# A state-space scan in a block kernel: exponents from 16-bit products, scores multiplied from PSUM on VectorE

## Chip, cores and metric

One Trainium2 chip, 8 cores. Each core runs the same program on one batch row (4096 tokens, width 1024); nothing passes between the cores. The metric is the device time of the slowest core in microseconds.

## What is computed

One block of three sublayers on float32 activations: SwiGLU feed-forward, hybrid mixer (pooling branch and state-space branch), SwiGLU feed-forward, each with an adaptive norm and a gate, then a final norm. The change is inside the scan of the mixer:

```
a = (dt * A)                      # per token and head, 24 heads in 4 groups of 6
a_cs = cumsum(a)                  # inside a chunk
scores = einsum('bclgn,bcmgn->bcglm', Cc, Bc)
M = scores[:, :, :, None] * jnp.exp(segsum(a))     # segsum[l, m] = a_cs[l] - a_cs[m], -inf above the diagonal
y_diag = einsum('bcgrlm,bcmgrp->bclgrp', M, xd)    # xd = xs * dt
states = einsum('bcmgn,bcmgrp->bcgrpn', Bc, xd * decay_states)
y_off  = einsum('bclgn,bcgrpn->bclgrp', Cc, prev) * exp(a_cs)
```

The kernel does it in chunks of 128 tokens, with tokens m on the partitions and l along the row.

## The kernel before

The 4096 tokens go through in 8 tiles of 512 (t = 0 to 7). One list of steps (`plan_steps`) gives the order of the work; each engine walks that list and issues its own part of every step, so each engine is a strict queue in that order, tied to the others by semaphores. A tile passes through: the first feed-forward, the input projection of the mixer (z, convolution channels, pooling), the scan, the output projection `mo`, the second feed-forward.

The scan of a tile has 16 items, i = 0 to 15: 4 chunks times 4 head groups of 6 heads. It is laid into slots (`ssd_slot`), three slots for each item. In each slot one step of a feed-forward is queued first: for tiles 0 to 6 the first feed-forward of tile t+1, for tile 7 the second feed-forward of tile 6. A feed-forward step is `a` (even slots 0 to 42), `b` (odd slots 1 to 43) or `o` (slots from 44 on), and is 8 (or 6) matmuls of 128x512 in bf16 on TensorE, line 884 for a and b, line 910 for o. During every scan the SiLU between a and b is made on ScalarE by exp, ln (lines 1083, 1085, in the a step) and exp (line 1093, in the b step), and VectorE then multiplies twice (lines 1294, 1298). I call slots 0 to 43 the a/b part and the slots from 44 on the o part. After its feed-forward step a slot has, for n = 3i, 3i+1, 3i+2, in this order:

- n = 3i: `yd` of item i-2 (TensorE: six products of the masked matrix MTt with xd; VectorE line 1417 adds to yt), ScalarE's square `sq2` of item i-3 (line 1196), `s1` of item i-1 (TensorE: exponent of heads 3 to 5, line 976, then `yo`, line 985; ScalarE exp, line 1182; GpSimd: first half of MTt, line 1509, and state decay, line 1516), `rh` of item i (VectorE line 1372: writes the 128x768 float32 operand of the exponent products, `av` times the triangle `tri`).
- n = 3i+1: `yn` of item i-3 (ScalarE), `ya` of item i-2 (GpSimd 1528), `st` of item i-1 (TensorE line 994; VectorE line 1404; GpSimd second half of MTt, line 1522), `T` of item i (TensorE line 964: the scores, 128x128 in PSUM bank 4).
- n = 3i+2: `ym` of item i-2 (GpSimd), `sta` of item i-1 (VectorE adds to the state, line 1411; ScalarE casts it, line 1188), `s0` of item i (TensorE: exponent of heads 0 to 2, line 971; ScalarE exp, line 1177; VectorE: scores times triangle into `smk`, line 1383, then xd, line 1387, and xdd, line 1392; GpSimd: yt, line 1498).

The exponent products are float32 matmuls: `ustr` (strictly lower ones, 128x128) as weights, 384 columns of `ex` streamed. Banks of PSUM are fixed in the scan: T in 4, s0 in 3, s1 in 7, yo in 6, and `st` and `yd` share 5; before it writes a bank, TensorE waits for the last reader (`bank_free`). So `yd` of an item waits until `sta` of that item has read bank 5.

Ahead of the scan the steps `d0` to `d3` make dt, `av` (= dt*A), the running sums and the decays of the tile (96 columns). In tiles 1 to 6 the last part of this lies beside the second feed-forward's output product of tile t-1; in tiles 0 and 7 it lies among the convolution steps, directly ahead of the scan.

Of the kernel before, what the change touches and what calls it, by code (L numbers as in the profile page):

```python
# [28 lines left out]
ITEM_STEPS = (("rh", 0), ("T", 1), ("s0", 2), ("s1", 3), ("st", 4), ("sta", 5), ("yd", 6), ("ya", 7), ("ym", 8),  # L29
# [86 lines left out]
def plan_steps():  # L116
# [16 lines left out]
    for t in range(NT):  # L133
# [3 lines left out]
        if t == 0:  # L137
            for n, g in enumerate(groups):
                L += g
                if 1 <= n < 9:  # L140
                    L.append(("sq", 1, 0, n - 1))
                if n == 10:
                    L.append(("nm", 1, 0))
                if 12 <= n < 20:
                    L.append(("nh", 1, 0, n - 12))
                if n in (29, 31, 33, 35):
                    L.append(dts[n // 2 - 14])
        elif t == NT - 1:
            nhs = norm_apply(t - 1, 2)
            for n, g in enumerate(groups):  # L150
# [5 lines left out]
                if n in (24, 26, 28, 30):  # L156
                    L.append(dts[n // 2 - 12])
        else:
# [98 lines left out]
class Plan:  # L257


    def __init__(self):  # L260
# [55 lines left out]
        for s in steps:  # L316
# [5 lines left out]
            elif k in ("up", "cv", "z", "pl", "nm", "d0", "d2") or (k == "mo" and s[3] == 0):  # L322
# [36 lines left out]
def build_program():  # L359
# [21 lines left out]
    cst_d = dram_in("cst", [128, 576])  # L381
# [30 lines left out]
    with ExitStack() as st:  # L412
# [11 lines left out]
        cst = sb("cst", [128, 576], F32)  # L424
        identf = cst[:, 0:128]
        tri = cst[:, 128:256]
        ustr = cst[:, 256:384]
        ones = cst[:, 384:512]
        invcnt = cst[:, 512:576]
# [4 lines left out]
        gs = sb("gs", [128, 3, 8], F32)  # L434
        gatec = sb("gatec", [128, 3, 8], F32)
# [8 lines left out]
        p16 = sb("p16", [128, 16], F32)  # L444
        rstdy = sb("rstdy", [128, T], F32)
        ss = sb("ss", [128, 4], F32)
        rs = sb("rs", [128, 4], F32)
        sc_f = sb("sc_f", [128, 8], F32)
# [13 lines left out]
        rstd = sb("rstd", [128, T], F32)  # L462
        state = sb("state", [128, NH, 64], F32)
        state_bf = sb("state_bf", [128, NH, 64], BF16)
        dtc = sb("dtc", [128, 8, MT * NH], F32)

        mix = sb("mix", [128, 6216], F32)
# [7 lines left out]
        smk = [mix[:, 2304 + 128 * i:2304 + 128 * (i + 1)] for i in range(2)]  # L475
# [4 lines left out]
        yn = [mix[:, o:o + 192].bitcast(BF16) for o in (2560, 2752, 5760, 5952)]  # L480
# [12 lines left out]
        wp_f, dtw_f = xbc_f[:, 0:512], xbc_f[:, 512:704]  # L493
        fg_fm = vecs2[:, 92:100]
        dtr, dtv, av, csv, dec_out, cdec, dst_, dts = [dtc[:, i, :] for i in range(8)]
# [29 lines left out]
        d_misc = sig("misc", range(11), 16)  # L525
# [29 lines left out]
        p_cs = sig("p_cs", K("d2"))  # L555
        p_T = sig("p_T", K("T"))
# [56 lines left out]
        v_rh = sig("v_rh", K("rh"))  # L613
        v_smk = sig("v_smk", K("s0"))
        v_xd = sig("v_xd", K("s0"))
        v_xdd = sig("v_xdd", K("s0"))
# [13 lines left out]
        g_M0 = sig("g_M0", K("s1"))  # L630
        g_cd = sig("g_cd", K("s1"))
        g_M1 = sig("g_M1", K("st"))
# [61 lines left out]
        def sp_prog(e):  # L694
# [37 lines left out]
            def sp_xt(s):  # L732
# [3 lines left out]
                if before[0] >= 0:  # L736
                    e.wait_ge(v_xdd.sem, v_xdd[before])
# [14 lines left out]
            def sp_yT(s):  # L752
# [5 lines left out]
                                      in_=yn[g]).then_inc(d_yT[g].sem, 16)  # L758
# [4 lines left out]
            e.dma_start(out=cst[:], in_=cst_d).then_inc(d_misc.sem, 16)  # L763
# [29 lines left out]
        def pe_prog(e):  # L793
# [13 lines left out]
            def bank_free(key):  # L807
# [31 lines left out]
                elif k == "d2":  # L839
                    e.wait_ge(v_dst.sem, v_dst[a])  # L840
                elif k == "T":
                    e.wait_ge(v_smk.sem, v_smk[a])
# [11 lines left out]
            def pe_setup():  # L854
                e.wait_ge(d_misc.sem, d_misc[10])
# [101 lines left out]

            def pe_T(s):
# [8 lines left out]
            def pe_s0(s):  # L967
                _, t, i = s
                e.wait_ge(v_rh.sem, v_rh[t, i])
                bank_free(s)  # L970
                e.matmul(bank(s, 384), lhsT=ustr, rhs=flat(ex[i % 2][:, 0:3, :]), start=True, stop=True).then_inc(p_s0.sem, 1)  # L971

            def pe_s1(s):
                _, t, i = s
                bank_free(s)
# [624 lines left out]
```

## Time and profile before

| | |
|---|---|
| runs (us) | 3637.84, 3659.25, 3347.6; median 3637.84 |
| profiled execution | 3355.85 us, span 3354.3 us on its slowest core |
| spans of the 8 cores | 3325.4 to 3354.3 us, mean granted clock 0.959 to 0.964 |
| TensorE busy | 2949.9 us (88%) |
| VectorE, ScalarE, GpSimd busy | 54%, 46%, 42% |
| chain that ended last | TensorE 66%, DMA 9%, VectorE 7%, issue 7%, ScalarE 6% |

The profiled execution is of the same kind as the run of 3347.6; the other two shown are of another kind, 8 to 9% longer. Only executions of the first kind are compared here.

In the rows, PE is TensorE, PEld its weight loads, DVE VectorE, ACT ScalarE, POOL GpSimd. A matmul's shown duration has a tail of pipeline behind its streaming; what a matmul costs its queue is the time from its start to the start of the next.

### The profile page before, as it was taken

Reading aid. Unit: us, or ns where it says so; the run is one execution under the profiler, and the core shown is the slowest. Engines: PE = TensorE matmul, PEld = TensorE weight load, DVE = VectorE, ACT = ScalarE, POOL = GpSimd, SP = SyncE. Lnnn points to the kernel's source line nnn. Section 1 sums busy time; section 2 is a strip of 40 time slices with the busy share of each in tenths; the row PEclk is TensorE's granted clock in tenths of the full one; section 3 lists DMA queues with packets and bytes.
Section 4 is the critical chain, followed back from the end, with each engine's and each line's share of the span. In section 5 each row is a group of like instructions: output and inputs, shape, how many; then the busy total and the mean of one; then the engine's idle time right before and its main releaser. Section 6 shows DMA issues by size and latency. Waiting matters only on the chain.

```text
span 3354.3 us, 55580 instructions; the slowest of 8 cores (3325.4 to 3354.3 us)
## 1 busy us (share of the span) xinstructions
PE 2949.9 (88%) x14139; PEld 1354.2 (40%) x14404; DVE 1818.6 (54%) x2689; ACT 1530.4 (46%) x3167; POOL 1405.6 (42%) x1418
## 2 busy tenths in 40 slices
PE   1558678798899999999999999999999999979988
PEld 0223234343444444444444444444444444434433
DVE  3232689455583538535682638445672648467422
ACT  2223465243464536445563536445553546366421
POOL 2123457332583227522482228521671238427511
PEclk9778889998999999999999999999999999989999
DMA  9998788859644555445444645544554545534334
GB/s 268 281 295 253 237 215 223 257 194 317 204 134 151 177 160 145 142 165 161 135 135 142 197 149 137 152 167 152 144 143 143 187 137 142 159 111 125 119 114 136
DMA packets 387076, 587.49 MB, mean 175 GB/s; under 512 B 142194, under 2 KB 274006, under 8 KB 386774
## 3 DMA queue, kind: packets, MB, share of 16 engines
q1 hardware_dynamic: 376614, 566.77, 56.1%
q10 hardware_dynamic: 10160, 17.15, 1.8%
q8 instruction: 133, 2.18, 0.3%
q14 instruction: 169, 1.38, 0.2%
HBM read 489.45 MB, written 65.01 MB: 165 GB/s over the span
## 4 chain that ended last, share of the span: by engine, by line
PE 66%; DMA 9%; DVE 7%; issue 7%; ACT 6%; SPq 3%; POOL 1%; DVEq 0%; ACTq 0%; POOLq 0%
PE PS L884 34%; PE PS L910 16%; PE PS L1018 6%; PE PS L934 4%; PE PS L976 3%; DVE sb_mix L1329 2%; DMA sb_xT<-ffn_in 2%; DMA sb_xT<-ffn_out 1%; PE PS L971 1%; DVE sb_th L1294 1%; DMA sb_stg<-w_ada 1%; ACT sb_th L1093 1%; DMA sb_stg<-ffn_in 1%; SPq L708 1%; ACT sb_th L1083 1%
## 5 line engine op out<-in xcount | busy, mean ns | idle before, releaser
L884 PE MATMUL PS<-sb_hTf,sb_ringF 128*128 128x512 bf16 x5488 | 1326.0, 386 | 154.5 <-DVE sb_th L1294 83.0
L884 PEld LDWEIGHTS PS<-sb_hTf,sb_ringF 128*128 128x128 bf16 x5632 | 549.6, 99 | 850.7 <-issue 261.3
L910 PE MATMUL PS<-sb_gT,sb_ringF 128*128 128x512 bf16 x2753 | 623.5, 381 | 13.2 <-DVE sb_ringF L1256 4.9
L1459 POOL TENSOR_TENSOR sb_acc<-sb_acc,sb_sqb 128x512 f32<-128x512 f32 x224 | 287.5, 1283 | 777.3 <-ACT sb_sqb L1069 768.8
L1329 DVE SCALAR_TENSOR_TENSOR sb_mix<-sb_mix,sb_vecs 128x512 f32<-128x512 f32 x480 | 400.7, 839 | 147.4 <-ACT sb_mix L1137 113.5
L1298 DVE TENSOR_TENSOR sb_gT<-sb_th,PS 128x512 bf16<-128x512 f32 x352 | 241.3, 685 | 343.9 <-PE PS L884 304.0
L910 PEld LDWEIGHTS PS<-sb_gT,sb_ringF 128*128 128x128 bf16 x2816 | 275.1, 98 | 344.6 <-issue 30.9
L884 PE MATMUL PS<-sb_mix,sb_ringM 128*128 128x512 bf16 x1495 | 366.7, 388 | 28.5 <-ACT sb_mix L1131 18.9
L1069 ACT ACTIVATE sb_sqb<-sb_xT 128x512 f32<-128x512 f32 x224 | 137.9, 624 | 389.0 <-DVE sb_xT L1308 314.1
L1308 DVE SCALAR_TENSOR_TENSOR sb_xT<-PS,sb_gatec,sb_xT 128x512 f32<-128x512 f32 x128 | 95.9, 749 | 334.5 <-PE PS L910 334.3
L1083 ACT ACTIVATE sb_th<-PS 128x512 f32<-128x512 f32 x198 | 117.8, 595 | 272.2 <-PE PS L884 271.4
L884 PEld LDWEIGHTS PS<-sb_mix,sb_ringM 128*128 128x128 bf16 x1536 | 152.1, 100 | 218.5 <-issue 47.6
L934 PE MATMUL PS<-sb_ringM,sb_mix 128*128 128x512 bf16 x768 | 191.4, 406 | 43.4 <-ACT sb_sz L1147 25.5
L1509 POOL TENSOR_TENSOR sb_mix<-sb_mix 128x384 bf16<-128x384 f32 x128 | 146.0, 1141 | 176.5 <-ACT sb_mix L1177 176.2
L1464 POOL COPY sb_halo<-sb_mix 128x3 f32<-128x3 f32 x160 | 42.7, 271 | 407.5 <-ACT sb_mix L1137 407.5
L1294 DVE TENSOR_TENSOR sb_th<-sb_th,PS 128x512 f32<-128x512 f32 x198 | 135.3, 683 | 122.6 <-ACT sb_th L1093 121.4
L1087 ACT ACTIVATE sb_th<-PS 128x512 f32<-128x512 f32 x154 | 91.7, 595 | 240.7 <-PE PS L884 240.6
L1287 DVE SCALAR_TENSOR_TENSOR sb_th<-sb_xT,sb_gs,sb_rstd 128x512 f32<-128x512 f32 x192 | 146.8, 791 | 92.3 <-ACT sb_rstd L1102 66.9
L1018 PE MATMUL PS<-sb_xbc,sb_ringM 128*128 128x512 bf16 x768 | 178.7, 381 | 2.3 <-DVE sb_ringM L1247 2.0
L1128 ACT COPY sb_mix<-PS 128x512 f32<-128x512 f32 x160 | 93.4, 584 | 157.1 <-PE PS L884 148.6
L1528 POOL TENSOR_TENSOR sb_mix<-sb_mix 128x384 f32<-128x384 f32 x128 | 155.2, 1213 | 23.4 <-DVE sb_mix L1417 23.4
L1372 DVE TENSOR_TENSOR sb_mix<-sb_dtc,sb_cst 128x768 f32<-128x768 f32 x128 | 161.9, 1265 | 0.0
(130 smaller groups left out, 3716.5 us busy)
## 6 DMA issues: line engine op xcount, KB each, us to landing
sb_ringF<-scr_a SPq DMA_DIRECT2D x154, 512.0 KB, 4.4
sb_ringF<-scr_b SPq DMA_DIRECT2D x154, 512.0 KB, 4.1
sb_ringF<-scr_o SPq DMA_DIRECT2D x112, 512.0 KB, 4.3
sb_ringM<-scr_cv SPq DMA_DIRECT2D x70, 512.0 KB, 4.3
sb_xT<-ffn_in SPq DMA_DIRECT2D x58, 512.0 KB, 10.5
sb_ringM<-scr_mo SPq DMA_DIRECT2D x56, 512.0 KB, 3.8
sb_xT<-w_ada SPq DMA_DIRECT2D x44, 512.0 KB, 7.6
sb_ringF<-scr_o SPq DMA_DIRECT2D x56, 384.0 KB, 3.4
```

Source lines behind the costliest of these rows:

```text
L884: mm = e.matmul(bank(s), lhsT=wview(r, u)[:, kc, q * 128:(q + 1) * 128], rhs=h[:, kc, :], start=(kc == 0), stop=(kc == 7))
L910: mm = e.matmul(bank(first), lhsT=wview("F", u)[:, kk, (dc % 2) * 128:(dc % 2 + 1) * 128], rhs=gT[:, k, :], start=(k == 0), stop=(k == NJ ...
L934: mm = e.matmul(bank(s).rearrange("p (a b) -> p a b", a=2), lhsT=hTm[:, kc, m * 128:(m + 1) * 128], rhs=ring["M"][:, n:n + 2, kc, :], star ...
L1018: mm = e.matmul(bank(first).rearrange("p (m l) -> p m l", m=MT), lhsT=wview("M", u)[:, kk, (dc % 2) * 128:(dc % 2 + 1) * 128], rhs=rhs, st ...
L1083: e.activation(out=th[:, j % 2, :], in_=bank(s), func=AF.Exp, scale=-1.0).then_inc(a_e.sem, 1)
L1287: e.scalar_tensor_tensor(out=th[:, kc % 2, :], in0=xT[:, t % 3, kc, :], scalar=gs[:, n, kc:kc + 1], in1=rstd[:], op0=ALU.mult, op1=ALU.mul ...
L1294: e.tensor_tensor(out=th[:, j % 2, :], in0=th[:, j % 2, :], in1=bank(("a", t, f, j)), op=ALU.mult).then_inc(v_w.sem, 1)
L1298: e.tensor_tensor(out=gT[:, j, :], in0=th[:, j % 2, :], in1=bank(s), op=ALU.mult).then_inc(v_g.sem, 1)
L1329: e.scalar_tensor_tensor(out=cacc[n % 2], in0=raw[n % 2][:, k:k + 512], scalar=convw_fm[:, k, cc:cc + 1], in1=cacc[n % 2], op0=ALU.mult, o ...
L1372: e.tensor_tensor(out=ex[i % 2], in0=hd(av, i).unsqueeze(2).broadcast_to([128, 6, 128]), in1=tri.unsqueeze(1).broadcast_to([128, 6, 128]), ...
L1459: e.tensor_tensor(out=acc[:], in0=acc[:], in1=sqb[:, P.sq_n[t, n, kc] % 2, :], op=ALU.add).then_inc(g_acc.sem, 1)
L1528: e.tensor_tensor(out=yt[i % 3], in0=yt[i % 3], in1=t1[i % 2], op=ALU.add).then_inc(g_ya.sem, 1)
```

## The change

- The exponent a_cs[l] - a_cs[m] is no longer a float32 product of `ustr` with `av*tri`. A new step `d4` (two halves, j = 0, 1, each 8 of the 16 items) makes the running sums of all heads on the rows of PSUM: 8 float32 products of 36 weight columns and 128 streamed columns, to partitions 0 to 35 and 64 to 99 in turn. VectorE splits the sums with six operations of 128x512 into three bf16 pieces whose sum is exact, and makes from them `csL` and `csR`. For each pair of items VectorE spreads `csR` over three heads twice (`rhs_half`, 128x384 bf16; steps `rh` and `T` of the even items), in place of one 128x768 float32 operation for each item.
- `s0` and `s1` are each two bf16 products of 384 columns that add in PSUM: `csL` (36 rows) with the spread `csR`, and the identity with `below` (-1e9 under the diagonal in place of a mask on the scores).
- `smk` and its operation are gone. The scores are multiplied into MTt by VectorE straight from PSUM, one 128x768 operation in step `st`, in place of two 128x384 operations on GpSimd. The bank of T is now free only when this is done, and `T` of an item moves from slot 3i+1 to slot 3i+2, behind `s0`.
- xdd moves from VectorE to GpSimd.
- `yn` goes to the place of `sz` that was read, so ScalarE's `sq2` no longer waits for a transpose. The constants are loaded by five DMAs in place of one; other buffers share memory.

```diff
-ITEM_STEPS = (("rh", 0), ("T", 1), ("s0", 2), ...
+ITEM_STEPS = (("rh", 0), ("T", 2), ("s0", 2), ...
@@ plan_steps: t == 0
-                if n in (29, 31, 33, 35):
-                    L.append(dts[n // 2 - 14])
+                if n in (27, 29, 31, 33):
+                    L.append(dts[n // 2 - 13])
+            L += [("d4", t, 0), ("d4", t, 1)]
@@ t == NT - 1
+            L += [("d4", t, 0), ("d4", t, 1)]
@@ other tiles
+            for n in range(2):
+                extra.setdefault((64 if t == 1 else 54) + 2 * n, []).append(("d4", t, n))
@@ bank_free
                 elif k == "T":
-                    e.wait_ge(v_smk.sem, v_smk[a])
+                    e.wait_ge(v_M.sem, v_M[a])
@@ TensorE
+            def pe_d4(s):
+                _, t, j = s
+                e.wait_ge(v_avx.sem, v_avx[t,])
+                bank_free(s)
+                for c in range(8):
+                    p0 = 64 * (c % 2)
+                    mm = e.matmul(bank(s)[p0:p0 + 36, (c // 2) * 128:(c // 2 + 1) * 128],
+                                  lhsT=avx[j][:, c, :, :, :].rearrange("p s h k -> p (s h k)"), rhs=tri, start=True, stop=True)
+                mm.then_inc(p_cst.sem, 1)
             def pe_s0(s):
-                e.wait_ge(v_rh.sem, v_rh[t, i])
+                e.wait_ge(v_rh.sem, v_rh[t, i - i % 2, 0])
                 bank_free(s)
-                e.matmul(bank(s, 384), lhsT=ustr, rhs=flat(ex[i % 2][:, 0:3, :]), start=True, stop=True).then_inc(p_s0.sem, 1)
+                r = slice(64 * (i % 2), 64 * (i % 2) + 36)
+                e.matmul(bank(s, 384), lhsT=csL[r, i // 2, :], rhs=flat(rhsB[r, 0:3, :]), start=True, stop=False)
+                e.matmul(bank(s, 384)..., lhsT=ident[:], rhs=below[:]...broadcast_to([128, 3, 128]),
+                         start=False, stop=True).then_inc(p_s0.sem, 1)
             def pe_yd(s):
-                e.wait_ge(g_M1.sem, g_M1[t, i])
+                e.wait_ge(v_M.sem, v_M[t, i])
@@ VectorE
+            def dve_d4(s):
+                e.wait_ge(p_cst.sem, p_cst[t, j])
+                e.tensor_copy(out=lt, in_=bank(s)).then_inc(v_sp.sem, 1)
+                e.wait_ge(v_sp.sem, v_sp[t, j, 0])
+                e.scalar_tensor_tensor(out=rstdy[:], in0=lt, scalar=not_lead, in1=bank(s), ...)
+                e.wait_ge(v_sp.sem, v_sp[t, j, 1])
+                e.tensor_copy(out=lt, in_=rstdy[:]).then_inc(v_sp.sem, 1)
+                e.wait_ge(v_sp.sem, v_sp[t, j, 2])
+                e.scalar_tensor_tensor(out=rstdy[:], in0=lt, scalar=last_piece, in1=rstdy[:], ...)
+                e.wait_ge(v_sp.sem, v_sp[t, j, 3])
+                e.tensor_scalar(out=rt, in0=rstdy[:], scalar1=side_r, scalar2=side_l, ...).then_inc(v_cs.sem, 1)
+                e.tensor_scalar(out=lt, in0=rstdy[:], scalar1=neg_side_l, scalar2=side_r, ...).then_inc(v_cs.sem, 1)
+            def rhs_half(t, i, hf):
+                e.tensor_tensor(out=rhsB[:, 3 * hf:3 * hf + 3, :], in0=csR[:, i // 2, :].unsqueeze(1).broadcast_to([128, 3, 128]),
+                                in1=bmask[:, 3 * hf:3 * hf + 3].unsqueeze(2).broadcast_to([128, 3, 128]), ...)
             def dve_st(s):
+                e.wait_ge(a_e1.sem, a_e1[t, i])
+                e.wait_ge(p_T.sem, p_T[t, i])
+                e.tensor_tensor(out=MTt[i % 2], in0=ex[i % 2], in1=bank(("T", t, i), 128).unsqueeze(1).broadcast_to([128, 6, 128]),
+                                op=ALU.mult).then_inc(v_M.sem, 1)
@@ GpSimd
             def pool_s0(s):
+                e.tensor_tensor(out=xdd[i % 2], in0=p6(xs_tok(i)), in1=bc6(hd(dts, i)), op=ALU.mult).then_inc(g_xdd.sem, 1)
             def pool_s1(s):
-                e.tensor_tensor(out=MTt[i % 2][:, 0:3, :], in0=ex[i % 2][:, 0:3, :], in1=smb, op=ALU.mult).then_inc(g_M0.sem, 1)
-            def pool_st(s):
-                e.tensor_tensor(out=MTt[i % 2][:, 3:6, :], in0=ex[i % 2][:, 3:6, :], in1=smb, op=ALU.mult).then_inc(g_M1.sem, 1)
```

## Rows read from the trace of the kernel before

**Rows 1.** The page: span, and busy time of each engine with its share.

```profile
span 3354.3 us, 55580 instructions; the slowest of 8 cores (3325.4 to 3354.3 us)
PE 2949.9 (88%) x14139; PEld 1354.2 (40%) x14404; DVE 1818.6 (54%) x2689; ACT 1530.4 (46%) x3167; POOL 1405.6 (42%) x1418
```

**Rows 2.** Stage's us, busy us by engine, clock: tile 2's a/b part; output product.

```profile
1269.00:1370.00 101.00, 94.72 (x474) 45.18 (x482) 88.46 (x136) 66.51 (x157) 81.69 (x76) 1.00 0.50 131
1230.00:1256.00 26.00, 25.84 (x120) 11.77 (x121) 7.83 (x11) 7.21 (x15) 7.74 (x6) 1.00 0.44 142
```

**Rows 3.** Groups by line: busy us, mean ns, idle before and its releaser.

```profile
L1372 DVE TENSOR_TENSOR sb_mix<-sb_dtc,sb_cst 128x768 f32<-128x768 f32 x128 | 161.9, 1265 | 0.0
...
L1308 DVE SCALAR_TENSOR_TENSOR sb_xT<-PS,sb_gatec,sb_xT 128x512 f32<-128x512 f32 x128 | 95.9, 749 | 334.5 <-PE PS L910 334.3
```

**Rows 4.** Timeline of tile 2's scan, TensorE: start, us, what.

```profile
1303.24 0.34 PE L1002 MATMUL PS<-sb_mix 128*128 128x64 bf16 x6 [1.01 <-DVE sb_state L1411]
...
1303.41 0.89 PE L976 MATMUL PS<-sb_mix,sb_cst 128*128 128x384 f32 x2
...
1304.14 0.33 PE L985 MATMUL PS<-sb_state_bf,sb_xbc 128*128 128x384 bf16 x1
...
1304.30 1.89 PE L884 MATMUL PS<-sb_hTf,sb_ringF 128*128 128x512 bf16 x8
...
1306.03 0.33 PE L994 MATMUL PS<-sb_mix,sb_xtok 128*128 128x384 bf16 x1
...
1306.24 1.89 PE L884 MATMUL PS<-sb_hTf,sb_ringF 128*128 128x512 bf16 x8
...
1307.97 0.81 PE L971 MATMUL PS<-sb_mix,sb_cst 128*128 128x384 f32 x2
...
1308.62 1.89 PE L884 MATMUL PS<-sb_hTf,sb_ringF 128*128 128x512 bf16 x7
...
1311.41 1.89 PE L884 MATMUL PS<-sb_hTf,sb_ringF 128*128 128x512 bf16 x8
```

**Rows 5.** The same stretch of the timeline, VectorE and ScalarE.

```profile
1302.55 0.55 DVE L1411 TENSOR_TENSOR sb_state<-sb_state,PS 128x384 f32<-128x384 f32 x1
...
1304.04 0.59 ACT L1083 ACTIVATE sb_th<-PS 128x512 f32<-128x512 f32 x1
...
1306.13 0.62 ACT L1093 ACTIVATE sb_th<-sb_th 128x512 f32<-128x512 f32 x1
...
1306.85 0.69 DVE L1294 TENSOR_TENSOR sb_th<-sb_th,PS 128x512 f32<-128x512 f32 x1 [0.63 <-ACT sb_th L1093]
...
1308.31 0.55 DVE L1404 TENSOR_TENSOR sb_mix<-PS,sb_dtc 128x384 f32<-128x384 f32 x1
...
1313.45 0.60 ACT L1083 ACTIVATE sb_th<-PS 128x512 f32<-128x512 f32 x1 [1.45 <-PE PS L884]
...
1318.31 0.55 DVE L1411 TENSOR_TENSOR sb_state<-sb_state,PS 128x384 f32<-128x384 f32 x1
```

**Rows 6.** What `yd` (line 1002) waited for, whole span: us, times.

```profile
  DVE sb_state L1411: 34.9, 45
  POOL sb_mix L1522: 13.7, 8
```

**Rows 7.** Timeline ahead of tile 2's scan: the float32 products of `d2`.

```profile
1228.81 0.36 PE L955 MATMUL PS<-sb_dtc,sb_cst 128*128 128x96 f32 x2
...
1229.00 0.39 PE L956 MATMUL PS<-sb_dtc,sb_cst 128*128 128x96 f32 x2
...
1229.22 2.11 PE L910 MATMUL PS<-sb_gT,sb_ringF 128*128 128x512 bf16 x9
```

**Rows 8.** Timeline where tile 7's scan begins.

```profile
3019.34 0.95 DVE L1372 TENSOR_TENSOR sb_mix<-sb_dtc,sb_cst 128x768 f32<-128x768 f32 x1
...
3023.60 0.69 DVE L1294 TENSOR_TENSOR sb_th<-sb_th,PS 128x512 f32<-128x512 f32 x1 [3.31 <-ACT sb_th L1093]
```

**Rows 9.** First of the eleven loads that the SP queue issues at the start, of constants.

```profile
1.07 0.41 SPq L763 DMA_DIRECT2D sb_cst<-cst  x1
```

More of the change, by code:

```diff
@@ L522, in build_program @@
         K = P.keys
-        d_misc = sig("misc", range(11), 16)
+        d_misc = sig("misc", range(15), 16)
         d_w = sig("w", range(3), 16)
@@ L612, in build_program @@
         v_dts = sig("v_dts", K("d3"))
-        v_rh = sig("v_rh", K("rh"))
-        v_smk = sig("v_smk", K("s0"))
+        v_avx = sig("v_avx", K("d1"))
+        v_sp = sig("v_sp", [k + (i,) for k in K("d4") for i in range(4)])
+        v_cs = sig("v_cs", [k + (i,) for k in K("d4") for i in range(2)])
+        v_rh = sig("v_rh", [k + (i,) for k in K("rh") if k[1] % 2 == 0 for i in range(2)])
+        v_M = sig("v_M", K("st"))
         v_xd = sig("v_xd", K("s0"))
-        v_xdd = sig("v_xdd", K("s0"))
         v_t1 = sig("v_t1", K("st"))
@@ L736, in sp_xt @@
                 if before[0] >= 0:
-                    e.wait_ge(v_xdd.sem, v_xdd[before])
+                    e.wait_ge(v_xd.sem, v_xd[before])
                     e.wait_ge(g_xsD.sem, g_xsD[before])
@@ L1354, in dve_d1 @@
                                 op=ALU.mult).then_inc(v_av.sem, 1)
+                e.wait_ge(v_av.sem, v_av[s[1:]])
+                for j in range(2):
+                    for side in range(2):
+                        op = e.tensor_copy(out=avx[j][:, :, side, :, :], in_=av[:, 48 * j:48 * j + 48].rearrange("p (c h) -> p c h", c=8)
+                                           .unsqueeze(3).broadcast_to([128, 8, 6, 3]))
+                op.then_inc(v_avx.sem, 1)
             def dve_d2(s):
@@ L1375, in dve_s0, with dve_T @@
+                rhs_half(t, i, 0)
+            def dve_T(s):
+                _, t, i = s
+                if i % 2:
+                    return
+                if i > 0:
+                    e.wait_ge(p_s1.sem, p_s1[t, i - 1])
+                rhs_half(t, i, 1)
             def dve_s0(s):
@@ L1377, in dve_s0 @@
                 px = p6(xs_tok(i))
-                e.wait_ge(p_T.sem, p_T[t, i])
-                if i >= 2:
-                    e.wait_ge(g_M1.sem, g_M1[t, i - 2])
-                else:
-                    e.wait_ge(g_halo.sem, g_halo[t, 19])
-                e.tensor_tensor(out=smk[i % 2], in0=bank(("T", t, i), 128), in1=tri, op=ALU.mult).then_inc(v_smk.sem, 1)
                 if i >= 2:
@@ L1555, in make_consts @@
 def make_consts():
-    cst = np.zeros((128, 576), np.float32)
+    cst = np.zeros((128, 587), np.float32)
     cst[:, 0:128] = np.eye(128, dtype=np.float32)
@@ L1559, in make_consts @@
     cst[:, 128:256] = (k[:, None] <= k[None, :]).astype(np.float32)
-    cst[:, 256:384] = (k[:, None] > k[None, :]).astype(np.float32)
-    cst[:, 384:512] = 1.0
+    cst[:, 256:384] = 1.0
     tt = np.arange(16)
     for gi, w in enumerate((2, 4, 8, 16)):
-        cst[:, 512 + gi * 16:512 + (gi + 1) * 16] = (1.0 / np.minimum(tt + 1, w)).astype(np.float32)[None, :]
+        cst[:, 384 + gi * 16:384 + (gi + 1) * 16] = (1.0 / np.minimum(tt + 1, w)).astype(np.float32)[None, :]
+    for r in range(128):
+        if r % 64 < 36:
+            side, head, piece = (r % 64) // 18, (r % 18 if r < 64 else (r - 64) % 18) // 3, (r % 64) % 3
+            cst[r, 448 + head] = 1.0
+            cst[r, 454] = -1.0 if piece >= 1 else 0.0
+            cst[r, 455] = -1.0 if piece == 2 else 0.0
+            cst[r, 456] = 1.0 if side == 0 else 0.0
+            cst[r, 457] = 1.0 if side == 1 else 0.0
+            cst[r, 458] = -1.0 if side == 1 else 0.0
+    cst[:, 459:587] = np.where(k[:, None] > k[None, :], -1e9, 0.0).astype(np.float32)
     return cst
```

150 lines of the change are left out of this document (86 added, 64 removed).

## The prediction

> **What bounds the kernel now.** I read the page first: TensorE is busy 88% of the span, no other engine over 54% [rows 1]. Then the busy time by stage, which says more. Beside the output product TensorE has no gap. In the a/b part of a scan it works 94.72 of 101 us, but VectorE works 88.46 of the same 101 [rows 2], so there two engines are nearly full and the question is what ties them. The clock granted is 1.00 in both stretches, so a matmul has its full speed and nothing is to be won or lost by the clock there.
>
> The timeline of the scan gives the tie. The pattern repeats every two items (six slots, three a and three b). At one point of it TensorE reaches `yd` and waits 1.01 us for VectorE's `sta`, line 1411, because both use bank 5; it is one of 45 such waits [rows 4, 6]. `sta` itself came late because it is queued behind the two multiplications of a b step, and these wait for ScalarE. So one closed loop runs through three engines: `sta` starts at 1302.55, the next `sta` in the same place starts at 1318.31, so its length is 15.76 us [rows 5]. In it are: `sta` to `yd` start 0.69; TensorE without a gap from 1303.24 through the a step that starts 1311.41, to ScalarE's exp of that step at 1313.45: 10.21 together; and from there, by ScalarE's three passes and VectorE's multiplications, 4.86 to `sta` [rows 4, 5]. The sum is 15.76. A faster product counts only if it is on this loop, and only until another loop is longer.
>
> **The exponent products.** The two float32 products take the queue 0.65 us for `s0` (1307.97 to 1308.62) and 0.73 for `s1` (1303.41 to 1304.14). A bf16 product of 384 columns takes 0.16 (1304.14 to 1304.30) [rows 4]. Two of these in place of each: 0.33. So `s0` gives 0.32 and `s1` 0.40, and the mask product is half of what is left. That a product with 36 rows costs as one with 128 I take from the columns being the same; the bounds are 0.16 for it and, if the array must run empty whenever it goes between 36 and 128 rows, 0.17 more at each such change, the tail by which a shown product (0.33) exceeds its cost in the queue (0.16) [rows 4]. Each `s` step has two such changes. I take 0 for the change, as the rows show neighbouring products of unlike width with no gap, and keep 0.17 for the range.
>
> Here a rule speaks against the change. The Trainium skill, TensorEngine Tiling (Array Packing), Key Properties, says that to go from one tiling of the array to another drains it. No row of TensorE named here has a tile other than 128*128, so no run shows it yet; by the rule every `s0` and `s1` pays twice, and its size would have to come from the trace afterwards.
>
> **What is late next.** Were nothing else changed, the loop would lose twice the 0.40 of `s1` and once the 0.32 of `s0`: 15.76 - 1.12 = 14.64 us. But `T` now waits for the multiplication M of the item before, and M stands in VectorE's queue in `st`, behind the b step of that slot for every second item (slot 3i+1 is odd for even i). Queued behind `T` on TensorE is the next feed-forward step, and with it everything. I follow it in the rows: `sta` starts 1302.55, ScalarE reaches the exp of the a step at 1304.04 (it first casts the state, which waits for `sta`), the b step's exp at 1306.13, VectorE multiplies from 1306.85 and is free for `st` at 1308.31 [rows 5]. M starts there. Its duration is shown by no row; a VectorE operation from SBUF and PSUM takes 0.55 for 384 columns [rows 5] and 0.75 for 512 [rows 3], so about 1.1 to 1.6 ns a column more, and I take 0.96 for 768 (bounds 0.95, the shortest row of 768 columns [rows 8], and 1.27, the mean of line 1372 [rows 3]). M ends 1309.27, plus the 0.14 that TensorE needed after `sta` (1303.10 to 1303.24): `T` starts 1309.41. TensorE without this wait would be there at 1303.24 + 0.17 (yd) + 0.33 (s1) + 0.16 (yo) + 1.73 (b step) + 0.16 (st) + 1.73 (a step) + 0.33 (s0), that is 1307.85, each from the starts of the rows [rows 4] with the new s0 and s1. So it waits 1.56 us.
>
> The new loop: `sta` to `T` 6.86; `T` itself 0.05 (`st` and `T` together are the 0.21 us from line 994 to the next step [rows 4], less 0.16); then b step 1.73, yd, s1, yo 0.66, a step 1.73, to the end of the a step: 11.04; to ScalarE's exp 0.3; the unchanged stretch 4.86. Sum 16.2 us, against 15.76: the pair of items becomes 0.44 us longer, though TensorE has 1.12 less to do on it. There are 7 such waits in a tile (items 2, 4 to 14) and 8 tiles: 56 x 0.44 = +25 us. VectorE's relief (`smk`, xdd and most of `rh`, which was 1.27 us for each item [rows 3]) and GpSimd's do not count here: VectorE is idle ahead of line 1294, waiting for ScalarE [rows 5].
>
> In the o part ScalarE and VectorE are slack and TensorE is the limit. Four `s` steps of a tile fall there: 2 x 0.32 + 2 x 0.40 = 1.44 us, 8 tiles: -12 us. At the end of each scan `yd` waits for GpSimd's half of MTt, 13.7 us in 8 waits [rows 6]; M on VectorE is done two slots earlier: -14 us.
>
> **The new step d4.** On TensorE it is 16 float32 products of 128 columns for each tile. The nearest rows are the float32 products of 96 columns of `d2`: 0.19 and 0.22 us from start to start [rows 7], so 0.27 at 128 columns, 4.4 us a tile. In tiles 1 to 6 it stands in the gapless output product [rows 2] and counts in full: 6 x 4.4 = +26 us. Bounds: half of it if the products to partitions 0 and 64 run side by side, 13 us; and 0.36 each (the shown duration [rows 7]), 35 us. On VectorE it is 12 operations of 128x512, of 0.75 us each by line 1308 [rows 3], 9 us. In tiles 2 to 6 it lies beside twelve output steps, where VectorE works 7.83 of 26 us [rows 2]: nothing; without this cover it would cost its 9 us. In tile 1 it is queued seven feed-forward steps of 1.73 us before the first `s0`, 12 us, which also covers it: 0. In tiles 0 and 7 it stands between the last convolution and the scan. In tile 7 VectorE ends the convolution at 3019.4 and is at the b step's multiplication at 3023.60 [rows 8]; with d4 and one half of `rh` (0.5) it is there at 3028.9: +5.3 us. Tile 0 the same: +11 us in all. The products of d4 are hidden there. Bounds 0 and 18.
>
> **Edits with one answer.** xdd on GpSimd, the wait of `sq2` dropped, the copies of `av` (four, beside the output product): 0, since GpSimd is 81.69 of 101 busy and loses two operations for one. Four more loads at the start at 0.41 us each [rows 9]: +1.6.
>
> **Sum.** +25 - 12 - 14 + 26 + 11 + 2 = +38 us on the profiled 3355.85: 3394 us (+1.1%). It is made against the profiled execution, which is 0.2% above the 3347.6 of the runs shown; the median, 3637.84, is 8% above it and of the other kind of execution, and is not what the sum is made for. About 2% is what a measurement of this kernel can tell from no change.
>
> **Rivals.**
> 1. *TensorE's saving comes through.* If the wait of `T` is short (ScalarE gets to the b step's exp earlier because `sq2`, `e1` and the cast no longer queue up as in these rows), the loop is 14.64 and not 16.2: 56 x 1.12 = -63 in place of +25. With the other terms: 3394 - 88 = 3306. For it: ScalarE works only 66.51 of 101, and all four engines get less to do in the scan. Against it: the cast of the state is on the way, whoever is idle.
> 2. *Slower than 2%: changes of tile cost.* If each change between 36 and 128 rows costs the tail of 0.17 and the 0.08 by which `s1` today takes longer than `s0` with the same columns [rows 4] (something of its weights is not hidden), there are two on each loop and eight in each o part: 0.25 x (2 x 56 + 8 x 8) = +44, so 3438. It decides from (67 - 38)/176 = 0.17 us a change. For it: weights and rows of the array are both exchanged within an `s` step, whose second product adds to the bank of the first. Against it: in the loop some of it falls ahead of `T` and is covered by the wait there; I have counted only what is behind `T`.
> 3. *It does not do what it says:* the sum in PSUM waits for the first product, so the pair costs as much as the float32 one did. Then 12 us and the rest of `T`'s cover are lost: in the loop s1 behind `T` is 0.40 longer, 56 x 0.40 = 22, in all 3428.
>
> The rule on tiling makes rival 2; with 0.17 as the price of its drain it gives 3394 + 30 = 3424.
>
> **Chances.** Forecast (within 3360 to 3420) 0.50; rival 1, 0.25; rival 2, 0.15; rival 3, 0.06; something else 0.04. The range reaches to rival 1 and rival 2: 3300 to 3440. Faster by over 2% (under 3289) needs rival 1 and more, with a cheap d4 (13 less): 0.10. Slower by over 2% (over 3423): rivals 2, 3 and the upper end of the forecast, 0.20. Within: 0.70.
>
> **What the new profile would show.** TensorE's line of `T` with waits on VectorE's M, 7 a tile and near 1.5 us each, where `T` had none; the distance of two `sta` 16.2 and not 15.76; `yd` no longer waiting for GpSimd; `s0` and `s1` at 0.33 from start to start, more if a change of tile costs; d4's products near 0.27 each; the start of tile 7's scan 5 us later. I am wrong if the distance of two `sta` falls towards 14.6, or if the two s products start far apart.

## The result, and the profile after

The changed kernel takes 3433.24 us, median of four runs (3407.7 to 3529.62); the kernel before, run beside it, 3496.45 (3347.6 to 3659.25). These medians hold executions in which the cores of one half of the chip show a lower granted clock and a longer time (0.908 to 0.911 in the one of 3529.62), and only the others are compared: the lowest are 3407.7 and 3347.6, and the ratio is **1.0168, 95% interval 1.012 to 1.0217**. The change makes the kernel 1.7% slower. The profiled executions are 3407.86 and 3355.85: +52 us, where +38 was forecast.

The page of the kernel after, span and busy time of the engines, answers to [rows 1]:

```profile
span 3406.3 us, 56107 instructions; the slowest of 8 cores (3393.2 to 3406.3 us)
PE 2956.8 (87%) x14660; PEld 1316.4 (39%) x14660; DVE 1756.1 (52%) x2690; ACT 1539.1 (45%) x3169; POOL 1163.5 (34%) x1290
```

VectorE lost 62 us of work and GpSimd 242, and the span grew: what they do in all was not the limit. TensorE is as busy as before, though its two float32 products per item are gone; the busy time hides what happened.

What `T` (line 992 now) waited for over the whole span, then the same for `yd` (line 1037): us, times. It answers to [rows 6].

```profile
  DVE sb_mix L1468: 55.9, 57
```

```profile
  DVE sb_state L1484: 45.0, 44
```

L1468 is M, the multiplication of the scores on VectorE. `T` waited for VectorE nowhere before; now it waits 57 times. The waits of `yd` for GpSimd are gone, those for `sta` are still there, and longer. M itself, in the groups by line:

```profile
L1468 DVE TENSOR_TENSOR sb_mix<-sb_mix,PS 128x768 bf16<-128x768 f32 x128 | 121.1, 946 | 1.3 <-ACT sb_mix L1221 0.5
```

The timeline of tile 2's scan, in time order over TensorE, VectorE and ScalarE, answers to [rows 4, 5]; columns are start, us, what, and in brackets the idle time before:

```profile
1306.67 0.55 DVE L1484 TENSOR_TENSOR sb_state<-sb_state,PS 128x384 f32<-128x384 f32 x1
...
1307.36 0.34 PE L1037 MATMUL PS<-sb_mix 128*128 128x64 bf16 x6 [0.98 <-DVE sb_state L1484]
...
1310.23 1.89 PE L901 MATMUL PS<-sb_hTf,sb_ringF 128*128 128x512 bf16 x8
...
1311.83 0.69 DVE L1335 TENSOR_TENSOR sb_gT<-sb_th,PS 128x512 bf16<-128x512 f32 x1 [0.17 <-DVE sb_th L1331]
...
1312.05 0.33 PE L1000 MATMUL PS<-sb_mix 36*128 36x384 bf16 x1
...
1312.31 0.34 PE L1001 MATMUL PS<-sb_below,sb_ident 128*128 128x384 bf16 x1
...
1312.44 0.95 DVE L1468 TENSOR_TENSOR sb_mix<-sb_mix,PS 128x768 bf16<-128x768 f32 x1
...
1313.53 0.22 PE L992 MATMUL PS<-sb_xbc 128*128 128x128 bf16 x1 [0.88 <-DVE sb_mix L1468]
...
1313.76 1.89 PE L901 MATMUL PS<-sb_hTf,sb_ringF 128*128 128x512 bf16 x8
...
1315.48 0.34 PE L1037 MATMUL PS<-sb_mix 128*128 128x64 bf16 x6
...
1315.76 0.33 PE L1009 MATMUL PS<-sb_mix 36*128 36x384 bf16 x1
...
1316.02 0.34 PE L1010 MATMUL PS<-sb_below,sb_ident 128*128 128x384 bf16 x1
...
1316.19 0.33 PE L1020 MATMUL PS<-sb_state_bf,sb_xbc 128*128 128x384 bf16 x1
...
1316.36 1.89 PE L901 MATMUL PS<-sb_hTf,sb_ringF 128*128 128x512 bf16 x8
...
1318.40 0.60 ACT L1118 ACTIVATE sb_th<-PS 128x512 f32<-128x512 f32 x1 [1.45 <-PE PS L901]
...
1322.90 0.55 DVE L1484 TENSOR_TENSOR sb_state<-sb_state,PS 128x384 f32<-128x384 f32 x1
```

Read it downwards as one loop. `sta` starts at 1306.67; the b step's second multiplication ends on VectorE at 1312.5, M runs behind it, and `T` starts at 1313.53, 6.86 us after `sta`, to the hundredth what was worked out. From there TensorE needs 2.83 us to the a step at 1316.36, ScalarE's exp of that step starts 2.04 later, and `sta` 4.50 after that. Sum 16.23. The next periods, between the starts of line 1484 at 1322.90, 1339.13 and 1355.36, are 16.23 too.

And the kernel before? The forecast took its loop from one place, 15.76 [rows 5]. Two periods further in the same tile, line 1411 again:

```profile
1333.72 0.55 DVE L1411 TENSOR_TENSOR sb_state<-sb_state,PS 128x384 f32<-128x384 f32 x1
...
1349.13 0.55 DVE L1411 TENSOR_TENSOR sb_state<-sb_state,PS 128x384 f32<-128x384 f32 x1
```

15.41, and 15.41 from 1318.31 to 1333.72 as well. The pair of items grew by 0.82 us, not 0.44.

A second way to keep accounts is by landmarks on TensorE: in each tile the first `s0`, the last `s0`, the first product of the mixer's output `mo`. Three stretches, summed over the tiles, after less before (each profile's own slowest core): first to last `s0` +50.7 us (tile 0 131.8 to 142.0, tile 1 114.8 to 122.5, tiles 2 to 6 about 114.9 to 120.3, tile 7 114.0 to 119.8); last `s0` to `mo` -16.0; `mo` to the next tile's first `s0` +24.3. The first scan began 4.9 us sooner. Together +54 at the last `mo`. The start of the first scan lies between 442 and 456 us in the profiles of all kernels here, so a few microseconds of it can't be assigned. The cores of one execution differ as much: on the eight cores of the kernel before it lies between 425 and 452. By the medians of the eight cores the four figures are +50.9, -15.4, +21.8 and -1.3, together +56; so the scans are firm, and 2 to 4 us of each of the last two are the choice of the core.

### The profile page after: what moved, and what is told of

Its sections match the earlier page's. It is cut to its first block, busy times and chain, and to the rows that moved or that the text cites. A ratio compares the mean times of both kernels' runs of the same rounds, so it can differ in the third digit from the quotient of the medians.

```text
span 3406.3 us, 56107 instructions; the slowest of 8 cores (3393.2 to 3406.3 us)
## 1 busy us (share of the span) xinstructions
PE 2956.8 (87%) x14660; PEld 1316.4 (39%) x14660; DVE 1756.1 (52%) x2690; ACT 1539.1 (45%) x3169; POOL 1163.5 (34%) x1290
## 4 chain that ended last, share of the span: by engine, by line
PE 57%; DVE 10%; issue 10%; DMA 9%; ACT 8%; SPq 3%; POOL 1%; DVEq 1%; ACTq 0%; POOLq 0%
PE PS L901 27%; PE PS L927 16%; PE PS L1053 6%; PE PS L951 4%; DMA sb_xT<-ffn_in 3%; DVE sb_th L1331 2%; ACT sb_th L1128 2%; DVE sb_mix L1366 2%; ACT sb_th L1118 2%; DVE sb_mix L1468 1%; DMA sb_xT<-ffn_out 1%; DMA sb_stg<-w_ada 1%; SPq L719 1%; DVE sb_state L1484 1%; DMA sb_mix<-ffn_out 1%
## 5 line engine op out<-in xcount | busy, mean ns | idle before, releaser
L901 PE MATMUL PS<-sb_hTf,sb_ringF 128*128 128x512 bf16 x5632 | 1340.7, 386 | 140.7 <-DVE sb_th L1331 84.6
L1345 DVE SCALAR_TENSOR_TENSOR sb_xT<-PS,sb_modc,sb_xT 128x512 f32<-128x512 f32 x128 | 95.9, 749 | 292.9 <-PE PS L927 292.2
L1324 DVE SCALAR_TENSOR_TENSOR sb_th<-sb_xT,sb_modc,sb_rstd 128x512 f32<-128x512 f32 x192 | 146.9, 791 | 93.2 <-ACT sb_rstd L1137 67.5
L1227 ACT CAST sb_state_bf<-sb_state 128x384 bf16<-128x384 f32 x128 | 65.5, 512 | 201.6 <-DVE sb_state L1484 200.4
L1110 ACT ACTIVATE sb_hTf<-sb_th,sb_modc 128x512 bf16<-128x512 f32 x128 | 91.2, 721 | 124.9 <-DVE sb_th L1324 124.9
```

Of the source, the lines that this page charges most:

```text
L901: mm = e.matmul(bank(s), lhsT=wview(r, u)[:, kc, q * 128:(q + 1) * 128], rhs=h[:, kc, :], start=(kc == 0), stop=(kc == 7))
L1324: e.scalar_tensor_tensor(out=th[:, kc % 2, :], in0=xT[:, t % 3, kc, :], scalar=gs[:, n, kc:kc + 1], in1=rstd[:], op0=ALU.mult, op1=ALU.mul ...
```

## The experiments

The theory at the start: `T`'s wait for M closes the loop and is the loss. Its rivals: the changes of the array's tile, and the price of the bf16 products themselves. "Pair" below is the distance of every second `s0` in the middle of tile 3: before 15.4, after 16.2. "Scan" is first to last `s0` of a tile in tiles 2 to 6: before 114.9, after 120.3. Ratios are to the kernel before, run on the same chip. The edits are shown shortened, in part in words.

**Take the wait away by a second bank.** `T` of even items goes to a free quarter of bank 7, so that two scores are alive at once; the second exponent product of an odd item, which shares that bank, waits for M of the item before.

```
-  bank(s, 128)                                   # T: bank 4
+  PS bank 7, columns 384 to 512, if i is even, else bank 4
+  if i % 2 == 1: wait v_M[t, i - 1]              # ahead of s1
```

> The changed kernel with the scores of even items written to the free columns of bank 7 and those of odd items left in bank 4, so that no product of scores waits for the multiplication M of the item just before. Theory A (the wait of T for M closes the longer loop): the 57 waits of T on M, 55.9 us, go to near 0, the distance of two sta of the same place falls from 16.2 to about 15.0 us (14.64 worked out, plus 0.1 for each of the changes of tile), a scan from 120.3 to about 112 us, and the whole to about 3345, 60 us under the changed kernel and about equal to the kernel before. Rival B (the products with two tiles, or the VectorE and ScalarE chain by itself, set the length): the waits only move to yd, the scan stays at 119 us or more and the time within 10 us of 3407.

3392.58 us, ratio 1.0126 (1.0101 to 1.015); pair 16.0, scan 118.5, where the theory had 15.0 and 112. `T` waits no more. What `s1` waited for now:

```profile
  DVE sb_mix L1436: 42.9, 56
```

L1436 is the second half of the shared right-hand operand (`rh`), which VectorE writes behind M, `sta` and xd. TensorE waits as often as for `T` before, one step later: the bank was the first in a row of waits of nearly the same length. Neither the theory's 3345 nor the rival's wait of `yd` came.

**Issue `T` one slot later, same bank.** `T` then comes behind M in any case, and the second `rh` half is written from the `s0` step.

```
-  ("rh", 0), ("T", 2), ("s0", 2), ("s1", 3)
+  ("rh", 0), ("s0", 2), ("T", 3), ("s1", 3)
```

> The changed kernel with T of an item queued one slot later, ahead of nothing but its own feed-forward step, at slot 3i+3 after s1; bank 4 is still single. Theory A: M of the item before has ended when TensorE comes to T (the wait was 1 us, the slot is 1.73 us), so the wait goes and the time is as in the kernel with two banks, about 3345. M of the item itself still has its scores in time, one slot ahead. Rival B: no change, 3400 or more. Rival C (the later T delays M and yd): waits of yd on M appear, the time lies between.

3376.42 us, ratio 1.0063 (1.0041 to 1.0086); pair 15.6, scan 115.4; the theory asked for 3345. Moving one product of 0.06 us by a slot, with the second `rh` half now ahead of xd on VectorE, returned 1% of the kernel, over half of the loss. The two moves were not tried apart. What `s1` (line 1009) still waited for:

```profile
  DVE sb_mix L1430: 13.5, 48
```

**The scores part alone**: the kernel before with M on VectorE out of PSUM and `T` in slot 3i+2; the triangle mask is left out, so the output is not the reference's. The float32 products stay.

```
-  smk = PS(T) * tri              # VectorE, 128 columns
-  MTt[0:3], MTt[3:6] = ex * smk  # GpSimd, two halves
+  MTt = ex * PS(T)               # VectorE, 768 columns
```

> The kernel before with the scores' part of the change alone: float32 exponent products as before, MTt by one VectorE operation straight from PSUM, T at slot 3i+2 behind s0 and its bank free after M. The triangle on the scores is left out, so entries above the diagonal are not masked. Theory A: the wait of T on M appears here too, 56 times; the loop has two float32 s products less help than in the changed kernel, 16.2 plus 0.2, so a scan is 121 us or more against 114.8 and the time is 3400 to 3420. Rival B (the loss comes from the bf16 products and their changes of tile): the time stays within 10 us of the kernel before, 3355.

3393.06 us, ratio 1.0125 (1.01 to 1.0149); pair 16.4, scan 121.3. What `T` waited for here:

```profile
  DVE sb_mix L1395: 51.2, 93
```

This half of the change makes a loss of 1.2% by itself, with no 36-row product in the program. `T` waits 93 times, not 56, and the time is 7 us under the range that was expected; the scan (121 or more) came as the theory has it.

**The products part alone**: the change with the scores left as they were before (masked by VectorE into `smk`, multiplied by GpSimd, `T` in slot 3i+1).

```
-  MTt = ex * PS(T)               # VectorE
+  smk = PS(T) * tri              # VectorE
+  MTt[0:3], MTt[3:6] = ex * smk  # GpSimd
```

> The changed kernel with the scores' part taken back: T at slot 3i+1, smk on VectorE, MTt in two operations on GpSimd; bf16 exponent products, d4 and xdd on GpSimd stay. Theory A: no wait of T on M, the products' saving of 0.2 to 0.4 us a step shows, the scan falls to about 111 us and the time to 3325 to 3340, below the kernel before. Rival B: the time stays at 3390 or more. Rival C (GpSimd, which now has xdd and both halves of MTt, 6.9 us of work for an item of 7 us, becomes the bound): the waits of yd on GpSimd grow and the time lies at 3350 or more.

Ratio 1.0058 (1.0014 to 1.0101); pair 15.3, scan 113.4. TensorE is rid of both float32 products, and the pair is 0.1 us shorter. No account that was given beforehand holds: the kernel is not below the one before but 0.6% above it, and the waits of `yd` for GpSimd did not grow (13.5 us in 8, against 13.7). By landmarks (medians of the eight cores, less before) the scans are 8 us shorter, the last `s0` to `mo` 3, and `mo` to the next scan is 21 longer: there `d4` stands. So this half has a loss of its own, outside the scans. What `s1` (line 1012) waited for:

```profile
  DVE sb_mix L1433: 13.3, 45
```

L1433 is the second half of the shared operand.

**No change of tile.** The full change, with `s0` and `s1` over all 128 rows.

```
-  r = slice(64 * (i % 2), 64 * (i % 2) + 36)
+  r = slice(0, 128)
```

> The kernel after, with both score-exponent products taken over all 128 rows of the array instead of 36 (the sums then hold the other rows' terms too, so the exponents are not the reference's; the work is otherwise the same). It removes four changes of the array's tile per item, about 0.10 us each in the trace of after, 0.4 us per item, 6.4 us per time tile, 51 us in all. Theory (T waiting for the VectorE mask product closes the loop, TensorE has slack there): the pair of items stays at 16.2 us (within 0.2), the scans stay at 120 (within 1.5), the time stays within 6 us of the kernel after, ratio to before 1.015 to 1.018. Rival (TensorE's own length sets the pair, and the changes of tile are the loss): the pair falls by 0.5 to 0.8 us, the scans to 114 to 116, the ratio to 1.003 or less.

3390.56 us, ratio 1.0136 (1.0116 to 1.0156); pair 16.0, scan 118.9. Its TensorE timeline around the same `T`:

```profile
1304.07 1.89 PE L901 MATMUL PS<-sb_hTf,sb_ringF 128*128 128x512 bf16 x8
...
1305.80 0.33 PE L1000 MATMUL PS<-sb_mix 128*128 128x384 bf16 x1
...
1305.96 0.33 PE L1001 MATMUL PS<-sb_below,sb_ident 128*128 128x384 bf16 x1
...
1307.48 0.22 PE L992 MATMUL PS<-sb_xbc 128*128 128x128 bf16 x1 [1.20 <-DVE sb_mix L1468]
...
1307.72 1.89 PE L901 MATMUL PS<-sb_hTf,sb_ringF 128*128 128x512 bf16 x8
```

Feed-forward step to `s0` 1.73 us, first to second product 0.16. With 36 rows these are 1.82 and 0.26: **a change of tile costs 0.09 us going in and 0.10 coming out**. Four are saved per item, 0.4 us. Yet the pair gains only 0.2, not the 0.8 of two items: a good part of the saving became a longer wait of `T` (1.20 here, 0.88 in the full change at the same place). The 0.2 are the two changes of the one `s1` that lies behind `T`, on the loop. The theory held for the pair and the scans (1.4 us less, 1.5 allowed), though not for the ratio, which it put at 1.015 or more, nor for the time (within 6 us; it fell by 15 or more); the 0.2 in the pair, which it took for noise, is what the loop gives when it is written out. The Trainium skill, TensorEngine Tiling (Array Packing), Key Properties, says that changing the mode drains TensorE; the trace agrees, with 0.10 us a change.

**Write the shared operand in one go**, on top of the later `T`: both halves at the start of the pair, where VectorE is idle.

```
   rhs_half(t, i, 0)
+  if i > 0: wait p_s1[t, i - 1]
+  rhs_half(t, i, 1)
```

> The kernel with T one slot later, and with the second half of the shared right-hand operand written right behind the first half at the start of the pair instead of two slots later. Theory (the loop is a chain of small waits, and after T the next is the second exponent product on that half, 13.5 us in 48 waits): the waits go, the pair falls from 15.6 to 15.3 to 15.4, scans 113.5 to 115, ratio to before 1.002 to 1.004 (1.0063 before the edit). Rival (the loop is now set by ScalarE's chain: exponentials, state cast, SiLU exponentials in order): pair stays 15.6, ratio stays 1.006; a second form of it: VectorE now waits for the exponent product at the start of the pair and delays the state, and the pair gets longer than 15.6.

3348.45 us, ratio 1.0016 (0.9999 to 1.0033); pair 15.3, scan 113.5. The whole change, with two issues moved, is level with the kernel before.

**M behind `sta`**, on top of that.

```
-  M; t1; sta       # VectorE's order
+  t1; sta; M
```

> The kernel of the run beside it, and with the mask product M (0.95 us) issued on VectorE behind the state's addition instead of ahead of it, so that t1 and the state come 0.95 us sooner and the diagonal products wait for M instead. Theory (what is late in the loop is the state's way: state product, addition, cast on ScalarE, and the exponentials queued behind the cast): the pair falls by a further 0.1 to 0.4 us, scans 110 to 114, ratio to before 0.997 to 1.001. Rival (the diagonal products are the late one, since the head of the next bank depends on them): their wait moves from the state's addition to M with the same sum or more, the pair stays or grows by up to 0.4, ratio 1.003 to 1.010.

Ratio 1.0224 (1.02 to 1.0249, from two executions); pair 16.0 to 17.9, scan 125. What `yd` waited for:

```profile
  DVE sb_mix L1478: 91.4, 56
```

The rival held, and by more than it gave: `yd` needs M and is one slot away, and behind `yd` is the whole queue of TensorE.

**The products part with the shared operand in one go.**

> The products part alone (16-bit products, scores masked on VectorE and multiplied on GpSimd as in the kernel before), with the second half of the shared operand written right behind the first. Theory (in the products part alone little waits for that half): the pair stays at 15.3 within 0.1, scans at 113.5 within 1, ratio to before 1.004 to 1.007 as without the edit. Rival (VectorE gives the half late there too): pair 15.0 to 15.1, scans 111, ratio 1.000.

3343.78 us, ratio **0.9988 (0.9977 to 0.9998)**; pair 15.0, scan 111.3. The rival held: the 45 waits of `s1` for that half are gone. It is the only kernel of this study whose interval lies below 1, and its gain of 0.1% is far under the scans' 3.6 us a tile: outside the scans `d4` takes back 2.3 us or more. Timeline of one period, `sta` to `sta`:

```profile
1303.79 0.55 DVE L1490 TENSOR_TENSOR sb_state<-sb_state,PS 128x384 f32<-128x384 f32 x1
...
1304.48 0.34 PE L1040 MATMUL PS<-sb_mix 128*128 128x64 bf16 x6 [0.50 <-DVE sb_state L1490]
...
1312.16 1.89 PE L904 MATMUL PS<-sb_hTf,sb_ringF 128*128 128x512 bf16 x8
...
1314.20 0.60 ACT L1121 ACTIVATE sb_th<-PS 128x512 f32<-128x512 f32 x1 [1.18 <-PE PS L904]
```

```profile
1318.70 0.55 DVE L1490 TENSOR_TENSOR sb_state<-sb_state,PS 128x384 f32<-128x384 f32 x1
```

`sta` to `yd` 0.69, to the a step 7.68, to its exp 2.04, to the next `sta` 4.50: 14.91. In the kernel before the steady period is the same but for the second term: 8.17 [rows 4]. So the bf16 products gave 0.49 there. Two `s1` and one `s0` should have given 1.12; the six changes of tile among them, at 0.10, take 0.6 back. That closes the account to 0.03.

**`yt` ahead of the b step's multiplications**, for every second item, where VectorE waits about a microsecond for ScalarE: on the products part, on the kernel before, and on the full change with the two issues moved.

```
-  b: th *= a, gT = th * b;  yd: yt += PS
+  yd: yt += PS;  b: th *= a, gT = th * b
```

> The products part alone with the shared operand written early, and one thing more: for every second item, VectorE issues the addition of the diagonal part (yt) ahead of the b step's two multiplications instead of behind them, where it is idle about a microsecond waiting for ScalarE. Theory (the state product waits for yt to free the bank, 0.35 us in 43 places, and the b step is bound by ScalarE, not by VectorE): these waits go, the pair falls from 15.0 to 14.6, scans from 111 to 108 to 109, ratio to before 0.991 to 0.995. Rival (the loop runs through the multiplications and the state's addition, which are now pushed back when the diagonal products are late): pair 15.0 or longer, ratio 0.999 to 1.003.

> The kernel before with only the reordering of yt of the run beside it. Theory (in the kernel before, the loop that sets the scan is the bank of the diagonal products and TensorE's own length with the two float32 products, and no wait on yt stands in it): pair 15.4 within 0.1, ratio 0.998 to 1.002. Rival (the reordering is a gain of its own): ratio 0.995 or less; then a gain of the same edit in the products part says nothing for the products.

> The change in full (scores and mask product on VectorE) with all three repairs: T one slot later, the shared operand written in one go at the start of the pair, and yt ahead of the b step's multiplications. Theory (33.9 us of waits of the state product on yt, 0.7 us in 47 places, go): pair from 15.3 to 14.8 to 15.0, ratio to before 0.993 to 0.998. Rival (M on VectorE, 0.95 us ahead of the state's addition, keeps the chain as long): pair 15.3, ratio 1.000 to 1.003.

Ratios 0.9985 (0.9945 to 1.0024), 1.0005 (0.996 to 1.0049), 0.9992 (0.9959 to 1.0025); pairs 14.9, 15.4, 15.3. No loop moved by more than 0.1. What `yd` waited for, in the products part without and with the reordering:

```profile
  DVE sb_state L1490: 26.0, 44
```

```profile
  DVE sb_state L1490: 49.2, 45
```

The state product no longer waits for `yt`, and `yd` waits for `sta` as much longer. The wait on `yt` was slack of the loop, not part of it. The rivals of the first and third came nearest (the ratios lie 0.0005 and 0.0008 under the ranges they gave), the theory of the second held.

**A quarter of `d4`'s products**, from tile 1 on.

```
-  for c in range(8):
+  for c in range(8 if t == 0 else 2):
```

> The products part with the shared operand written early, and from tile 1 on only two of the eight float32 products in each half of d4 (one of four column blocks; the rest of the exponent operand is then what the bank held, so the output is not the reference's). Theory (the products go to partitions 0 and 64 side by side, 0.125 us each, 1.00 us a half, and TensorE has no gap around them): 1.5 us less in each of tiles 1 to 6, and about that in tile 7, 9 to 11 us in all, ratio to before 0.3 points lower than without the edit. Rival (TensorE has slack around d4, the 2.3 us more from d2 to the first exponent product being VectorE's or a wait): less than 3 us, ratio unchanged within 0.1 points.

Ratio 0.9974 (0.9929 to 1.0019): too wide to tell 9 us. By landmarks, `d2` to the first `s0` fell from 34.7 to 33.4 in each of tiles 2 to 6, 1.3 of the 1.5 us left out, by 0.8 in tile 1 and not at all in tile 7 (38.9 both times). So in those tiles `d4` on TensorE does count nearly in full; that the whole time follows isn't shown.

## Why the prediction was right, and where it was wrong

**Right.** That a new loop through `T` and M would take the place of the old one and be longer, though TensorE has less to do. The number of waits (57 for 56), M's duration (0.946 for 0.96), `sta` to `T` 6.86, the new period 16.2. The two parts run alone confirm the place: M on VectorE makes the scans over 6 us a tile longer and costs 1.2%; with the products alone the scans get shorter, and their 0.6% lies outside, where `d4` stands. `yd`'s waits for GpSimd are gone. From the last `s0` to `mo` it is 16.0 us less over 8 tiles. Tile 7's scan starts 5.4 us later after `d2` (5.3 forecast; 34.3 us became 39.7, but the kernel before with `yt` early has 32.9 there with the same steps, so about 1.4 us of it is not firm). Rival 1 (3306) did not come; with the loop through `T` removed in full, the time is still no better than 0.9988. The waits of `T` themselves were forecast at 1.56 us and are 0.98 in the steady part, since TensorE comes to `T` later than was thought (in the timeline above 5.98 us after `sta`, where 5.30 was worked out).

**The step that failed: "I take 0 for the change".** The price of a change of tile is 0.10 us, inside the bounds that were given (0 to 0.17), and it was left out of the sum. Behind `T` on the loop are two of them, 0.2 of the 0.82 us; in the o parts eight for each tile, 0.8 us. With five loops in a tile that is 8 us and 6, 14 us in all that the sum had at nothing. The reason given, that the rows show neighbours of unlike width without a gap, bears on columns and not on rows. Rival 2 had the mechanism and the count, at 0.25 each.

**Two more terms of the same loop.** `T` was to cost 0.05 us to the next step. It does when it did not wait (line 992 starts at 1304.43 in this tile, the next step at 1304.49); behind a wait the next step starts 0.23 later (1313.53 to 1313.76). That is 0.18 more in every loop; what makes it is not shown. And the old period was read as 15.76 from one place. Its last stretch, exp to `sta`, is 4.86 there [rows 5] and 4.50 in the steady periods. All of the difference lies between ScalarE's last pass and VectorE's multiplication behind it, 1.07 us from start to start there (1315.77 to 1316.84) and 0.71 one period later (1331.54 to 1332.25); what held VectorE that once stays open. The same 0.36 stood in the forecast new loop, so it canceled in the difference, and the 16.2 came out right because this error covered the two that were missing: 16.2 - 0.36 + 0.2 + 0.18 = 16.2. Last, the count: 7 loops a tile were forecast, after the waits. In a scan only five pairs of items, 4 to 13, have both ends on the loop; in tiles 3 to 6 it grew from the first `s0` to that of item 14 by 4.5 us (5 x 0.82 and 0.4 around them), where 7 x 0.44 = 3.1 were forecast.

**The o part: -12 forecast.** From the first o step to the end of the last `yd` tile 2 took 18.77 us before and 17.69 after, -1.08; the forecast has -1.44 for the products and -1.71 for the wait on GpSimd, -3.15. Missing are 0.8 for eight changes of tile and a wait of `T` that falls in this part, 0.98 and the gap behind it. The forecast had counted that wait among the seven at 0.44, as if a loop covered the rest of it; here there is no loop, and it counts whole.

**`d4` on TensorE: +26 forecast.** It is half of that. The timeline of the kernel after, ahead of tile 2's scan, the float32 products of `d2` and one half of `d4` (with the step that follows each):

```profile
1246.12 0.36 PE L972 MATMUL PS<-sb_dtc,sb_cst 128*128 128x96 f32 x2
...
1246.31 0.39 PE L973 MATMUL PS<-sb_dtc,sb_cst 128*128 128x96 f32 x2
...
1246.54 0.81 PE L927 MATMUL PS<-sb_gT,sb_ringF 128*128 128x512 bf16 x3
```

```profile
1253.11 1.07 PE L982 MATMUL PS<-sb_cst,sb_rstdy 128*36 128x128 f32 x16
...
1254.11 2.12 PE L927 MATMUL PS<-sb_gT,sb_ringF 128*128 128x512 bf16 x9
```

Eight products (16 records) in 1.00 us, 0.125 each, less than `d2`'s 0.19 of fewer columns. The records start in pairs, 0.007 us apart: the products to partitions 0 and 64 run side by side, and the lower bound of 13 us was the right value. The way in costs 0.09 more: the first starts 0.31 behind the last matmul of the feed-forward step, where 0.22 is usual. Twice 1.09 is 2.2. From `d2` to the first `s0` it is +2.9 in tile 1 and +2.3 in tiles 2 to 6, 14 us. From `mo` to the next scan there are 4.5 us more than `d4` explains, most of it between tiles 0 and 1 (+6.6). By the medians of the eight cores it is 2 us (+4.8 between tiles 0 and 1), so part of it is the choice of the core; the rest was not tried by itself.

**Tiles 0 and 1.** Every tile was given the same loop. Tile 0's scan grew by 10.2 and tile 1's by 7.7, where later ones grew by 5.5. With `T` moved and the operand written early tile 0 is at 132.7, against 131.8 before, so it is the same mechanism at a higher price. Why it is higher there stays open.

**The sum again**, as landmarks give it, against the forecast: the a/b parts 8 x (4.5 - 3.1) = +11; the o parts 8 x (3.15 - 1.1) = +16; tiles 0 and 1 beyond the others (4.7 and 2.2) +7; `d4`, 20 measured in tiles 1 to 7 where 31 stood, -11; `mo` to the next scan, the rest, +4.5; the start of the first scan, found at -4.9 where `d4` and the loads had +7, -12 (-1.3 by the medians, then -8), and within what differs between cores and profiles. Together +15.5 on the +38: 53.5, against 54 at the last `mo` and 52 in the executions. So the nearness of 3394 to 3408 owes something to terms that went the other way.

## What to carry to other kernels

Where a period closes through several engines, write the loop out before and after and price the difference; moving a multiplication from GpSimd to VectorE, alone, took 297 us of work off GpSimd and cost 1.2%, since it put the release of a bank behind a queue. Read the period at three places before you trust one: here one was 0.36 us longer than its neighbours. When a wait is taken away and the time stays, look which step waits as often as the old one did; only the edits that take a wait off the loop (`T` a slot later, the operand in one go) gave time; one that takes slack (`yt`) moved the wait elsewhere.

## What the runs showed of the hardware

A product of 36 rows between products of 128 starts 0.09 us late, and the one behind it 0.10 late; a bf16 product of 384 columns costs 0.16, so two changes cost more than the product. With 128 rows in its place both are gone.

Beside that stand the float32 products to partitions 0 and 64 in turn, each of 36 columns of weights and 128 moving columns: eight in 1.00 us, the way out to the bf16 step behind them included, and 0.09 on the way in.

`T`, a product of 128 columns, delays its successor by 0.17 us more when it had to wait (0.23 against 0.06 from start to start). This is no rule for every product: in the kernel before, the step behind `yd` starts 0.17 us after it whether `yd` had waited (44 times) or not (76).
